# Sparse attention: other page slots for the keys, values sent by two queues, rounded 0/1 masks, a shorter selection

**Profiler page.** One profiled execution on the slowest core, in us unless ns is written; L12 is line 12 of the kernel. 1 busy time (PEld: TensorE's weight loads), 2 busy tenths in 40 slices (PEclk: granted clock), 3 DMA queues, 4 the chain that ended last, 5 costly groups with the idle time before them and its releaser, 6 DMA issues.

```text
span 1444.3 us, 28367 instructions
## 1 busy us (share of the span) xinstructions
PE 1398.7 (97%) x11508; PEld 1288.7 (89%) x11508; DVE 1057.4 (73%) x1366; ACT 349.4 (24%) x670; POOL 353.8 (24%) x300
## 2 busy tenths in 40 slices
PE   9999999999988988999999999999999999999997
PEld 9999999996343987999999999999996669999996
DVE  6977686768877546797768697768677676887764
ACT  5111102002453434421110221110202455221100
POOL 0533212005400023453311253311200002543310
PEclk9999999999898999999999999999999879999998
DMA  8443542665787104644355344354261305444152
GB/s 324 169 155 113 193 164 89 223 218 171 272 292 284 55 3 179 226 152 169 116 186 201 139 157 164 117 189 169 89 215 65 145 34 226 174 152 170 53 171 79
DMA packets 63202, 233.40 MB, mean 162 GB/s; under 512 B 9019, under 2 KB 18816, under 8 KB 46204
## 3 DMA queue, kind: packets, MB, share of 16 engines
q1 hardware_dynamic: 50970, 224.82, 44.2%
q10 hardware_dynamic: 11554, 6.37, 1.5%
q0 software_dynamic: 576, 0.74, 0.2%
HBM read 225.67 MB, written 6.10 MB: 160 GB/s over the span
## 4 chain that ended last, share of the span: by engine, by line
PE 55%; DVE 2%; ACT 1%; DMA 1%; issue 1%; POOL 1%; DVEq 0%; ACTq 0%; POOLq 0%
PE psum L193 16%; PE psum L195 16%; PE psum L194 15%; PE psum L262 1%; PE psum L267 1%; PE psum L263 1%; DMA ring<-in_w_gu 1%; PE psum L393 0%; POOL ysq_ab_out L3097 0%; PE psum L389 0%; PE psum L386 0%; DMA ring<-in_w_cd 0%; PE psum L2942 0%; PE psum L2891 0%; PE psum L2822 0%
## 5 line engine op out<-in xcount | busy, mean ns | idle before, releaser
L193 PE MATMUL psum<-x_hi_r,pair_hi 128*128 128x288 f32 x1736 | 514.7, 296 | 3.0 <-PEq L123 2.2
L195 PE MATMUL psum<-x_hi_r,ring_r 128*128 128x288 f32 x1736 | 514.5, 296 | 0.0
L194 PE MATMUL psum<-x_lo_r,pair_hi 128*128 128x288 f32 x1608 | 474.8, 295 | 0.0
L188 DVE TENSOR_TENSOR ring_r<-ring,pair_hi 128x2048 fp32r<-128x2048 f32 (+1 forms) x129 | 336.2, 2608 | 26.8 <-ACT pair_hi L183 23.0
L193 PEld LDWEIGHTS psum<-x_hi_r,pair_hi 128*128 128x128 f32 x1736 | 328.1, 189 | 4.4 <-issue 3.2
L195 PEld LDWEIGHTS psum<-x_hi_r,ring_r 128*128 128x128 f32 x1736 | 327.7, 189 | 0.0
L194 PEld LDWEIGHTS psum<-x_lo_r,pair_hi 128*128 128x128 f32 x1608 | 303.5, 189 | 0.0
L193 PE MATMUL psum<-hidden_hi_r,down_hi 128*128 128x288 f32 x704 | 208.4, 296 | 0.0
L194 PE MATMUL psum<-hidden_r,down_hi 128*128 128x288 f32 x704 | 207.7, 295 | 0.0
L195 PE MATMUL psum<-hidden_hi_r,down_r 128*128 128x288 f32 x704 | 207.0, 294 | 0.0
L744 POOL TENSOR_TENSOR hidden<-silu,up 128x288 f32 x88 | 126.5, 1438 | 147.9 <-ACT silu L662 145.3
(11 more groups left out here) (562 smaller groups left out, 1866.6 us busy)
## 6 DMA issues: line engine op xcount, KB each, us to landing
ring<-in_w_gu SPq DMA_DIRECT2D x87, 1024.0 KB, 4.9
down<-in_w_down SPq DMA_DIRECT2D x64, 704.0 KB, 4.2
ring<-in_w_ab SPq DMA_DIRECT2D x18, 1024.0 KB, 5.2
ring<-in_w_cd SPq DMA_DIRECT2D x12, 1024.0 KB, 5.9
ring<-in_cache_k SPq DMA_DIRECT2D x32, 256.0 KB, 4.5
index_keys<-in_cache_k SPq DMA_DIRECT2D x32, 256.0 KB, 5.7
index_keys<-in_cache_i ACTq DMA_DIRECT2D x64, 64.0 KB, 2.7
eight_pages_ds<-in_cache_v SPq DMA_DIRECT2D x16, 256.0 KB, 6.6
```

Of the source, the lines that this page charges most:

```text
L188: return eng.tensor_tensor(lo, a, hi.bitcast(F32), ALU.subtract)
L193: pe.matmul(out, w_hi, x_hi, start=start, stop=False)
L194: pe.matmul(out, w_hi, x_lo, start=False, stop=False)
L195: return pe.matmul(out, w_lo, x_hi, start=False, stop=stop)
```

**Starting point.**

| what | value |
|---|---|
| time, median of 3 executions | 1447.81 us (1439.43 to 1448.03) |
| profiled execution: time, span | 1446.08 us, 1444.3 us |
| granted TensorE clock, mean | 0.974 |
| TensorE, VectorE, ScalarE, GpSimd busy | 97%, 73%, 24%, 24% |
| eight heads and second key products, from the first head's scores to the last key product | 376.75 to 428.6 us |
| ScalarE's copy of one group's key products (L2045, three parts) | 1.17 us, after head 7 |
| GpSimd between its last transfer in the heads and its next work | 381 to 451 us |

**Reference program.**

```python
def sparse_attend(q, kg, vg, valid):
    logits = jnp.einsum('bqhd,bqkhd->bqhk', q, kg) * DH_A ** -0.5
    logits = jnp.where(valid[:, :, None, :], logits, -jnp.inf)
    p = jax.nn.softmax(logits, axis=-1)
    return jnp.einsum('bqhk,bqkhd->bqhd', p, vg)

# prompt: of the keys up to the token, the 64 with the largest index score
isc = indexer_scores(qi, ki, wi)           # sum over 16 heads of relu(q.k) * w
vals, sel = lax.top_k(isc, topk)
# sample: the same over 1024 cached keys (8 pages of 128, by page_table) and the new ones, topk = 256
```

**Change tried.**

- Masks hold 0 and 1 in place of 0 and -1e30; a rounded (fp32r) product with -1e30 times the identity (`far`) adds the mask of both token tiles in one matmul per head. The spread of the samples' mask is rounded too (`bsel_r`, scaled by 1e30).
- The copy of the index scores into `work` is gone (the last accumulation writes there), and the mask takes one operation per tile.
- `n_above` is counted by an accumulating copy on ScalarE; the selection ends in `rank - 1 + above`.
- Keys use all six slots; only sequences 6 and 7 reuse one. Values of sequences 0 and 1 are sent by GpSimd once the first key products are done, the others by SyncE.
- The second key products are split: the first half stands behind head 6, the second half and the rest behind the heads. ScalarE copies the first group's products in head 4 instead of after head 7. `STEPS` moves three sorting steps from heads 3 to 5 into head 6.

```diff
-STEPS = (4, 8, 20, 29, 32, 35, SORTED + 2, SORTED + 5, SORTED + 9)
+STEPS = (4, 8, 20, 29, 31, 33, 35, SORTED + 5, SORTED + 9)
+KEY_BANKS = ((6, 7, 5), (5, 6, 7))
...
+        mask_r = nc.alloc_sbuf_tensor_at("mask_r", [P, 2 * P + TP], F32R, offset=c.z_offset + 8 * NT * 4)
+        mp, far = mask_r[:, 0:P + TP], mask_r[:, P + TP:2 * P + TP]
...
-        KEY_SLOTS = (0, 1, 2, 3, 0, 1, 2, 3)
-        VALUE_SLOTS = (4, 5, 0, 1, 2, 3, 4, 5)
+        KEY_SLOTS = (0, 5, 2, 1, 4, 3, 0, 1)
+        VALUE_SLOTS = (5, 2, 0, 1, 3, 4, 5, 2)
...
             for u in range(2):
                 sp.wait_ge(S["kv_used"], 2 + 2 * u)
-                for b in range(4, 8):
+                for b in (6, 7):
                     load("cache_k", b, KEY_SLOTS[b], range(4 * u, 4 * u + 4))
...
+            pool.wait_ge(S["pool_moved"], 128)
+            for b in (0, 1):
+                for j in range(NPG):
+                    page = pool.value_load(table[0:1, bass.ds(b * NPG + j, 1)], min_val=0, max_val=c.n_pool - 1)
+                    if j == 0:
+                        pool.wait_ge(S["kv_used"], 4)
+                    pool.dma_start(page_of(VALUE_SLOTS[b], j),
+                                   c.ins["cache_v"][bass.ds(page, 1)].rearrange("a p n -> (a p) n")).then_inc(S["pool_moved"], 16)
...
-                for t in range(2):
-                    mm = pe.matmul(out[t], c.ident[:, :], mp[:, t, 0:SEEN[t]], start=False, stop=True, skip_group_check=True)
-                mm.then_inc(S["sp_sum"], 1)
+                pe.matmul(B[h % 2][:, 0:P + TP], far, mp[:, :], start=False, stop=True, skip_group_check=True).then_inc(S["sp_sum"], 1)
...
                 if h == 2:
-                    key_scores(0)
+                    for ch in range(3):
+                        key_scores(0, ch)
+                if h == 6:
+                    key_scores(1, 0)
             probs_out(7)
             values(6)
             values(7)
             rk.decay_products(pe)
-            key_scores(1)
-
+            key_scores(1, 1)
+            rk.decays_taken(pe)
+            rk.rate_products(pe)
+            key_scores(1, 2)
+            rk.rates_taken(pe)
             pe.wait_ge(S["ms_done"], 1)
-            rk.rates_taken(pe)
             for ch, (c0, w) in enumerate(CHUNKS):
-                pe.matmul(B[ch][:, 0:w], bsel[:, 0], iss[:, c0:c0 + w], start=True, stop=True).then_inc(S["mb_sum"], 1)
+                pe.matmul(B[ch][:, 0:w], idx.bsel_r[:, 0], iss_r[:, c0:c0 + w], start=True, stop=True).then_inc(S["mb_sum"], 1)
...
+                if h == 4:
+                    keys_out(0)
             norm(7)
             pt_out(act, 7)
-            keys_out(0)
             rk.decay_inputs(act)
             rk.decays_out(act)
+            act.wait_ge(S["above_set"], 1)
+            act.activation(above, above, ACT.Copy, accum_out=n_above[:, 0:1]).then_inc(S["above_set"], 1)
...
-            ln(dve.tensor_copy(work[:, :, :], ip[:, :, :]))
...
-            ln(dve.tensor_scalar(work[:, :, :], work[:, :, :], -2.0e38, NEG, ALU.is_gt, ALU.mult))
-            dve.tensor_tensor(mp[:, :, :], work[:, :, :], cmask[:, :, :], ALU.add).then_inc(S["mp_done"], 1)
+            dve.scalar_tensor_tensor(mp[:, 0:P], work[:, 0, 0:P], -2.0e38, cmask[:, 0, 0:P], ALU.is_gt, ALU.max)
+            dve.scalar_tensor_tensor(mp[:, P:P + TP], work[:, 1], -2.0e38, cmask[:, 1], ALU.is_gt, ALU.max).then_inc(S["mp_done"], 1)
...
-                ln(dve.tensor_scalar(above, iss[:, :], kth[:, 0:1], None, ALU.is_gt))
-                dve.tensor_reduce(n_above[:, :], above, AX_X, ALU.add)
+                dve.tensor_scalar(above, iss[:, :], kth[:, 0:1], None, ALU.is_gt).then_inc(S["above_set"], 1)
...
-                ln(dve.tensor_tensor(rank[:, :], rank[:, :], above, ALU.add))
-                ln(dve.tensor_scalar(iss[:, :], rank[:, :], -NEG, NEG, ALU.mult, ALU.add))
-                dve.tensor_tensor(iss[:, PAST:KEYS], iss[:, PAST:KEYS], nmask32[:, :], ALU.add).then_inc(S["ms_done"], 1)
+                dve.scalar_tensor_tensor(iss_r[:, 0:PAST], rank[:, 0:PAST], -1.0, above[:, 0:PAST], ALU.add, ALU.add)
+                ln(dve.scalar_tensor_tensor(rank[:, PAST:KEYS], rank[:, PAST:KEYS], -1.0, above[:, PAST:KEYS], ALU.add, ALU.add))
+                dve.tensor_tensor(iss_r[:, PAST:KEYS], rank[:, PAST:KEYS], nmask32[:, :], ALU.add).then_inc(S["ms_done"], 1)
```

More of the change, by code:

```diff
@@ L1606, in __init__ @@
         self.wmask = c.sb("wmask", [P, 4, NS], ctx=ctx)
-        self.bsel = c.sb("bsel", [NS, 2, P], ctx=ctx)
+        self.bsel, self.bsel_r = c.two_types("bsel", [NS, 2, P], ctx)
         self.numbers = {}
@@ L1624, in dsa_stage @@
     S = {n: c.stage_sem(n + "_ds") for n in (
-        "ki_sq", "ki_sum", "ki_sd", "ki_done", "wi_done", "qi_done", "qz_zero", "qz_done",
+        "ki_sum", "ki_root", "ki_done", "wi_done", "qi_done", "qz_zero", "qz_done",
         "ip_sum", "ip_rel", "ip_acc", "is_sum", "is_rel", "is_used", "is_out",
-        "tp_max", "tp_rep", "mp_done", "q_moved", "ts_max", "ms_done",
+        "tp_max", "tp_rep", "mp_done", "pool_moved", "ts_max", "ms_done", "above_set",
         "sp_sum", "ri_done", "nb_done", "sp_exp", "pn_done", "pt_sum", "pt_out", "op_sum", "op_out",
@@ L1640, in dsa_stage @@
         eight_pages = sb("eight_pages", [P, NPG, 512])
-        shared = sb("shared", [P, 160 + 1536 + 16 + 2 * KEYS])
+        shared, shared_at = c.place("shared_ds", [P, 160 + 1536 + 16 + 2 * KEYS], F32, ctx)
         early = ymix[:, 0:4].rearrange("p a t -> p (a t)")
@@ L1646, in dsa_stage @@
         qz = shared[:, 672:1696].rearrange("p (b h n) -> p b h n", b=NB, h=HP)
+        iss_r = nc.alloc_sbuf_tensor_at("iss_r", [NS, KEYS], F32R, offset=shared_at + 1712 * 4)
         iss, rank = (shared[0:NS, 1712 + i * KEYS:1712 + (i + 1) * KEYS] for i in range(2))
@@ L1654, in dsa_stage @@
         ip, work = ymix[:, 4:6, 0:TP], z[:, 10:12, 0:TP]
-        mp = z[:, 8:10, 0:TP]
+        mask_r = nc.alloc_sbuf_tensor_at("mask_r", [P, 2 * P + TP], F32R, offset=c.z_offset + 8 * NT * 4)
+        mp, far = mask_r[:, 0:P + TP], mask_r[:, P + TP:2 * P + TP]
         quarters = z[:, 10:16].rearrange("p a t -> p (a t)")
@@ L1677, in dsa_stage @@
         rk = recurrence(c, z, vtok, ymix, ymix_lo, idx, S, par, zlast, shared, eight_pages, two_pages, joined)
-        KEY_SLOTS = (0, 1, 2, 3, 0, 1, 2, 3)
-        KEY_LOADS = (1, 1, 1, 1, 2, 2, 2, 2)
-        VALUE_SLOTS = (4, 5, 0, 1, 2, 3, 4, 5)
-        VALUE_LOADS = (1, 1, 3, 3, 3, 3, 2, 2)
+        KEY_SLOTS = (0, 5, 2, 1, 4, 3, 0, 1)
+        KEY_LOADS = (1, 1, 1, 1, 1, 1, 2, 2)
+        VALUE_SLOTS = (5, 2, 0, 1, 3, 4, 5, 2)
+        VALUE_LOADS = (2, 2, 3, 3, 2, 2)
+        HALF_LANDED = (2, 5)
         def page_of(slot, j):
@@ L1689, in page_of, with key_parts, by_page @@
             return two_pages[:, (j - 6) * 512:(j - 5) * 512] if j >= 6 else spare[:, PIECES[j]:PIECES[j] + 512]
+        def key_parts(slot, ch):
+            def by_page(a):
+                return a.rearrange("p (j h n) -> p j h n", h=HP, n=P)
+            if slot == 5:
+                return [(0, 512, by_page(eight_pages[:, 4 * ch:4 * ch + 4].rearrange("p j n -> p (j n)")))]
+            if slot < 4:
+                return [(0, 512, by_page(slots[slot][:, 2048 * ch:2048 * ch + 2048]))]
+            if ch == 0:
+                return [(0, 384, by_page(spare[:, PIECES[0]:PIECES[2] + 512])), (384, 128, by_page(spare[:, PIECES[3]:PIECES[3] + 512]))]
+            return [(0, 256, by_page(spare[:, PIECES[4]:PIECES[5] + 512])), (256, 256, by_page(two_pages[:, :]))]
         B = c.banks
@@ L1709, in load_halves @@
                     for e in range(2):
-                        load(src, b + e, slots_of[b + e], range(4 * u, 4 * u + 4), 4 + u)
+                        load(src, b + e, slots_of[b + e], range(4 * u, 4 * u + 4), HALF_LANDED[u])
             send_pair_loop(c, sp, stream, RING, 3)
@@ L1720, in sync @@
                 sp.dma_start(dst, c.ins[src]).then_inc(idx.par_loaded, 16)
-            idx.read_numbers(sp, c, 2, 3)
+            idx.read_numbers(sp, c, 4)
             sp.wait_ge(c.pair_done, first + npairs)
             load("cache_k", 0, KEY_SLOTS[0])
-            load("cache_v", 1, VALUE_SLOTS[1])
-            load("cache_v", 0, VALUE_SLOTS[0], range(3, NPG))
+            load("cache_k", 1, KEY_SLOTS[1])
+            load("cache_k", 4, KEY_SLOTS[4], range(3, NPG))
             rk.shift_store(sp)
-            idx.read_numbers(sp, c, 4, 5)
+            idx.read_numbers(sp, c, 2, 3)
+            idx.read_numbers(sp, c, 5)
             sp.wait_ge(S["qi_done"], 1)
@@ L1731, in sync @@
             sp.wait_ge(c.pair_done, first + npairs + 2)
-            load("cache_k", 1, KEY_SLOTS[1])
+            load("cache_k", 3, KEY_SLOTS[3])
             rk.mask_load(sp)
@@ L1735, in sync @@
                 sp.wait_ge(S["is_sum"], 3 * u + 2)
-                load("cache_k", 2 + u // 2, KEY_SLOTS[2 + u // 2], range(4 * (u % 2), 4 * (u % 2) + 4))
+                b = 2 if u < 2 else 5
```

(93 more changed lines are left out.)

**Predicted.** Sparse-attention softmax was taken as released by the later of the selection's mask and the second key products. Key products 2 us and spread 1 us summed to about 3 to 4 us: 1444 us, 1437 to 1449 8 times in 10.

**After the run.** Run time went up by 0.74%.

| | before | after |
|---|---|---|
| time, median of 20 executions each | 1442.80 us (1437.88 to 1448.28) | 1452.72 us (1448.05 to 1461.65) |
| profiled execution: time, span | 1446.08 us, 1444.3 us | 1455.40 us, 1453.7 us |
| granted TensorE clock, mean of the profiled execution | 0.974 | 0.970 |

The changed kernel takes 1.0074 times as long, 95% interval 1.0059 to 1.009: some 10 us slower.

A forecast was written before the change was run, and what follows sets the result against it.

The forecast's parts named there:

- fills some waiting, but delays head 7: Half of the second key products, moved between heads 6 and 7 on TensorE: head 7 about 1 us later.
- bring nothing directly: Earlier pages: no direct gain, since no value product waited for one.
- GpSimd's values coming late: Sixteen page transfers at over 2.5 us each; first value products wait some 8 us; net 4 us slower, 1452 us.
- 2 us from the key products: On TensorE, second key products done near 426.5 us instead of 428.6: 2 us gained.
- 1 us from the spread: Rounded spreading of the mask shortens from 2.1 us to well under 1, VectorE's three additions following each other: 1 us gained.
- The local sizes: On TensorE, mask additions of some 0.9 us save an estimated 0.5 per head; the spread's 2.1 falls well under 1.
- The mask and the copy ahead of the heads: Work before the heads that ends before the index scores do: brings nothing.
- the selection's mask: On VectorE, about 1.9 us taken away mostly pays for later head 7; mask ready near 425.8 us, off the path.

The follow-up runs named there:

- the arithmetic alone: Kernel before with only masks of zeros and ones in rounded products and the shorter selection, its count on ScalarE: 1442.61 us, ratio 1.0000.
- the first four experiments: Changed kernel with keys ahead of GpSimd's values 0.9996, with the moved half back 1.0015; kernel before with the change's arithmetic 1.0000; changed kernel with the wait filled 1.0061.
- the keys first: Changed kernel with GpSimd's values of sequences 0 and 1 sent only after all key pages of sequences 6 and 7 landed: 1444.78 us, ratio 0.9996.

**Why the prediction was wrong.**

The forecast was some 3 to 4 us less; the changed kernel takes 1.0074 times as long, some 10 us more.

**The main cause.** TensorE waits 10.26 us for key pages, because two queues share the DMA engines just when one of them is on the path. The first half of the second key products was moved from behind the eight heads to between heads 6 and 7, at 407.7 us. It waits for sixteen key pages of sequences 6 and 7, issued from 392.9 us. From 396.9 us GpSimd sends sixteen value pages, first used at 451 us, over the same engines, which were full at 386 to 396 GB/s; the last key page landed near 417.8. With GpSimd's pages held until those keys had landed, and nothing else changed, the wait was gone and the ratio was 0.9996 (0.9967 to 1.0026). With the moved half put back behind the heads instead, GpSimd sending as in the changed kernel, it was 1.0015 (0.9993 to 1.0038). So the loss needs both, the earlier place and the second sender. The Trainium skill, in "DMA: Bandwidth & Descriptors", section "Issuing engines are not separate DMA queues", says that transfers started by the scalar, sync or gpsimd engine run on the same 16 DMA engines and interleave; the trace agrees, at 386 to 396 GB/s with two senders against 386 to 398 with one.

A third condition was not varied. The moved half reads only the first four pages of each of the two sequences, and these eight had landed by 404.3 us, before head 6 ended at 407.7; the code waits for all sixteen. By these landing times a wait for the eight alone would have let the moved half start without a pause, GpSimd's pages or not, but no run tried it.

**The step that failed.** The prediction said that the moved half "fills some waiting, but delays head 7" by about 1 us, and that earlier pages "bring nothing directly". Without saying so, it took the keys to be there at 407 us. A row before it showed otherwise: in the kernel before, the same products waited 0.30 us for a key page at 419.07 us, and the stretches of that trace show the DMA engines full from 404 to 416 us. The bytes to be moved had not become fewer, 32 pages either way, so a product placed 11 us earlier could wait 10. The way to a slower time that it named, GpSimd's values coming late, looked at the wrong pages: the values were in time, the keys that shared the engines with them were not. A page cost GpSimd 1.15 us, not the 2.5 that this needed. That its 1452 us for that case lies beside the measured 1452.72 is luck: it stood for 4 us above the 1447.81 of the first three executions.

**What the wait dragged along.** Head 7 hangs on the moved products, and VectorE's last merges and the selection hang on head 7: VectorE idled 12.83 us. TensorE's granted clock fell to 0.50 in the wait, and the moved half took 5.04 us instead of the 3.61 it took with GpSimd's pages held. The clock was back at 0.89 to 0.96 from 420 to 428 us and then fell again, so that the decay products of RWKV-7, the first work behind the heads, took 4.21 us instead of 2.18. This second fall is not the wait's: with GpSimd's pages held, and no wait, they took 4.21 us as well, and 19.5 us passed from head 7's scores to the spread mask against 19.3, in a kernel whose ratio was 0.9996. In these profiles, then, the loss is the wait and the slower moved half. Filling the wait with other products gave 1.0061 (1.0033 to 1.0088) against 1.0074; as the filling ran some 1.7 us past the last key's landing, that run does not price the clock.

**The terms of the gain.** The forecast added 2 us from the key products and 1 us from the spread, and had no term for the clock. The local sizes were nearly right (a mask 0.44 us instead of 0.92, the first part of the spread 0.75 instead of 2.12), but they did not reach the time. With GpSimd's pages held and the heads' waits on ScalarE filled with thirteen products of no use, so that the clock stayed at 1.00, the key products were done at 426.73 us (forecast 426.5) and the first transposes behind the softmax came 2.6 us earlier than before. Without the filling the decay products took 4.21 us, and the spread began at 430.65 us, 2.0 later than before (head 0 had begun 1.1 later). With the filling, 1.42 us went into a new wait for value pages, and the rest was not measurable: 1.0002 (0.9981 to 1.0022). The rounded products and the shorter selection alone, with transfers and order of before, took 1442.61 us, ratio 1.0000 (0.9979 to 1.0022). So the gain of 3 to 4 us is not confirmed in any kernel; that it was lost to clock and pages is seen in single profiles, not shown by the times. One thing in the times points the same way. Against a straight line through times and mean clocks of the kernel before (about 10 us per 0.01 of clock), the executions with GpSimd's pages held lie 4.3 us low in the median, with the heads filled as well 3.8, with the arithmetic alone 4.1: the size forecast, but at mean clocks of 0.972 to 0.974 instead of 0.977. That is a correlation. A low clock while TensorE waits lowers the mean as well, so it does not show that the clock took the gain.

**Right.** The mask and the copy ahead of the heads brought nothing: VectorE's idle time before the index scores rose from 1.05 to 2.65 us. With GpSimd's pages held, head 7's scores came 0.7 us later than before, counted from head 0's (33.26 against 32.60 us); the forecast was about 1. Counted in the same way, the selection's mask was ready at 425.7 us (forecast 425.8) and stayed off the path.

**What to carry to other kernels.**

Before a consumer is moved forward, find in the trace when its data land, not when the engine is free; a wait of 0.3 us on a DMA beside full DMA engines says that the data, not the work, set the earliest place. Where the DMA engines are full, a second sender adds no bandwidth (386 to 396 GB/s with two, 386 to 398 with one): order the transfers by when they are needed, with a wait on the urgent ones' arrival if need be. Look too at whether a wait asks for more than the products behind it read; here it asked for sixteen pages where eight were read. And when work is taken off TensorE where other engines pace it, look at the clock of the waits that remain before the saving is booked.

**What the runs showed of the hardware that was not expected.**

Executions of one kernel spread by some 1% (1436.72 to 1452.06 us for the kernel before), and the mean granted clock goes with it: over the 31 executions of the kernel before beside the first four experiments the time rose by about 10 us per 0.01 of clock lost (correlation -0.94, a straight line through times and clocks of the executions). Their mean clock was 0.977; that of the arithmetic alone 0.973, with the keys first 0.972, in the changed kernel 0.970. The kernels with less work on TensorE in this stage had less clock; a saving may vanish that way, but no run shows that it did. A long wait at 0.50 lowers the mean as well, so the mean alone does not say what the clock cost.

The accumulating copy on ScalarE (32 x 1056) took 1.06 us and 0.18 us to read the sum. It hid behind VectorE's scan only where ScalarE was free: after, VectorE waited 1.38 us for it, since on ScalarE the copy stands behind the work on the decay products, which ran at the lower clock; with the key products behind the heads it waited not at all.
